# Sample attention inside the prompt heads, and the linear attention's merge under the samples' value products

**Profile.** The page is one execution under the profiler, slowest core; times in us unless marked ns, Lnnn a source line. Parts: engine busy times, 40 slices in busy tenths (PEclk is TensorE's granted clock), DMA queues, the critical chain, the costliest instruction groups (busy, mean ns, idle before and its releaser), DMA issues.

```text
span 1321.3 us, 22578 instructions
## 1 busy us (share of the span) xinstructions
PE 1253.5 (95%) x9576; PEld 1191.6 (90%) x9576; DVE 599.3 (45%) x785; ACT 430.7 (33%) x555; POOL 94.9 (7%) x127
## 2 busy tenths in 40 slices
PE   6999999999999999999798789999999999999895
PEld 6999999999998999998566379999999999999794
DVE  5443422344436585553454262754341233433647
ACT  4322122222234333111563182432222222233534
POOL 7100000000010011120100001000000000001001
PEclk9999999999999999999889689899999999999898
DMA  5222222222132122130422132022222322124201
GB/s 197 91 69 95 71 96 88 96 95 83 41 122 92 49 78 67 51 116 17 156 87 79 63 113 96 1 80 80 87 72 96 103 89 95 59 74 151 69 1 68
DMA packets 40803, 110.16 MB, mean 83 GB/s; under 512 B 4962, under 2 KB 7026, under 8 KB 40610
## 3 DMA queue, kind: packets, MB, share of 16 engines
q1 hardware_dynamic: 38930, 103.13, 23.8%
q0 software_dynamic: 1232, 5.01, 1.1%
q10 hardware_dynamic: 576, 1.08, 0.2%
HBM read 103.57 MB, written 5.64 MB: 83 GB/s over the span
## 4 chain that ended last, share of the span: by engine, by line
PE 88%; ACT 5%; DVE 4%; issue 2%; DMA 1%; SPq 0%; ACTq 0%; DVEq 0%
PE PS L502 67%; PE PS L513 9%; PE PS L758 1%; PE PS L534 1%; ACT w_hi L1030 1%; DVE w_lo L1439 1%; PE PS L904 1%; PE PS L785 1%; PE PS L895 1%; DMA raw<-in_w_in 1%; PE PS L984 1%; PE PS L665 0%; PE PS L927 0%; PE PS L815 0%; PE PS L906 0%
## 5 line engine op out<-in xcount | busy, mean ns | idle before, releaser
L502 PE MATMUL PS<-a_hi,w_hi 128*128 128x272 f32 x1680 | 353.2, 292 | 12.4 <-DVE w_lo L1612 7.7
L502 PE MATMUL PS<-a_lo,w_hi 128*128 128x272 f32 x1680 | 349.9, 290 | 0.0
L502 PE MATMUL PS<-a_hi,w_lo 128*128 128x272 f32 x1680 | 348.0, 288 | 0.0
L502 PEld LDWEIGHTS PS<-a_hi,w_hi 128*128 128x128 f32 x1680 | 265.4, 190 | 17.2 <-issue 11.7
L1439 DVE TENSOR_TENSOR w_lo<-raw,w_hi 128x2048 fp32r<-128x2048 f32 (+3 forms) x95 | 182.9, 1925 | 202.8 <-ACT w_hi L1030 202.8
L502 PEld LDWEIGHTS PS<-a_lo,w_hi 128*128 128x128 f32 x1680 | 266.2, 190 | 0.0
L502 PEld LDWEIGHTS PS<-a_hi,w_lo 128*128 128x128 f32 x1680 | 265.9, 190 | 0.0
L1030 ACT ACTIVATE w_hi<-raw 128x2048 fp32r<-128x2048 f32 (+3 forms) x95 | 151.6, 1596 | 73.7 <-PE PS L502 63.6
L1133 ACT ACTIVATE work<-work 128x544 f32<-128x544 f32 x44 | 29.1, 661 | 326.6 <-DVE work L1537 326.6
L1537 DVE TENSOR_TENSOR work<-PS,rstd 128x544 f32<-128x544 f32 x43 | 31.2, 726 | 211.6 <-PE PS L502 202.7
L502 PE MATMUL PS<-h_hi,w_hi 128*128 128x272 f32 x584 | 121.0, 289 | 0.0
(11 more groups left out here) (388 smaller groups left out, 1577.2 us busy)
## 6 DMA issues: line engine op xcount, KB each, us to landing
raw<-in_f_in SPq DMA_DIRECT2D x86, 512.0 KB, 4.4
raw<-in_f_out SPq DMA_DIRECT2D x32, 384.0 KB, 3.4
raw<-in_f_out SPq DMA_DIRECT2D x32, 320.0 KB, 3.1
raw<-in_w_rest SPq DMA_DIRECT2D x40, 256.0 KB, 2.8
k_pages<-in_cache_sb_k SPq DMA_DIRECT2D x16, 256.0 KB, 2.8
raw<-in_w_out SPq DMA_DIRECT2D x8, 512.0 KB, 4.8
raw<-in_ple_w_gate SPq DMA_DIRECT2D x8, 512.0 KB, 4.3
x<-in_x SPq DMA_DIRECT2D x8, 272.0 KB, 7.1
```

Of the source, the lines that this page charges most:

```text
L502: last = mm(PS[0:width, 4 * quad + 2 * c + half, 0:HALF], wt[:, cols], act[:, k, half * HALF:(half + 1) * HALF], start=(k == 0 and n == 0) ...
```

**Timings so far.**

- median of three runs: 1321.71 us (1320.59 to 1323.2)
- the profiled execution: 1323.19 us, span 1321.3 us, mean granted clock 0.965
- TensorE busy: 1253.5 us, 95% of the span
- VectorE, ScalarE, GpSimd busy: 599.3, 430.7, 94.9 us
- the chain that ended last: PE 88%, ACT 5%, DVE 4%, issue 2%, DMA 1%

**Computes.**

```python
def sb_attend(q, k, v, q_pos, k_pos, bias):
    z = einsum('bqhd,bkhd->bhqk', q, k) * SB_DH ** -0.5 + bias
    valid = k_pos[None, :] < q_pos[:, None]
    log_stay = where(valid, log_sigmoid(-z), 0.0)
    after = cumsum(log_stay, axis=3, reverse=True) - log_stay
    w = where(valid, exp(log_sigmoid(z) + after), 0.0)
    return einsum('bhqk,bkhd->bqhd', w, v)

# prompt: 512 queries and keys; samples: 4 queries each, 256 keys from two
# cached pages of 128 and the 4 new ones

def merge(o_gla, g_out, o_sb, gla_norm, sb_norm, w_out):
    a = rmsnorm(o_gla, gla_norm) * silu(g_out)
    s = rmsnorm(o_sb, sb_norm)
    return concatenate([a, s]) @ w_out
```

**Modification.** The samples' logits, softplus and sums are issued between the later prompt heads instead of behind them, and the pages of keys are spread over more logit units. The mask is added by TensorE (a product of the identity with the mask ahead of the diagonal blocks) and the magnitude is taken by ScalarE. The softplus is split into a high and a low part, and the running sums are two products in the rounded float32 type instead of one in plain float32. Three buffers hold softplus instead of two. The linear attention's tiles are normed between the samples' value products, and the high and low parts of the merged tiles come later in the order of ScalarE and VectorE. The last eight value pages go to other buffers.

```diff
-        sb_s = [scratch(spare[1], 0, [P, 1280]), scratch(extra_flat, 0, [P, 1280])]
+        gone = proj[:, GQ:GQ + 4].rearrange("p k a t -> p (k a t)")
+        sb_s = [scratch(spare[1], 0, [P, 1280]), scratch(extra_flat, 0, [P, 1280]), scratch(gone, 0, [P, 1280])]
+
+        spare_at = (at["out"][0] + 1) % 2
+        h_row = h_hi[:].rearrange("p k t -> p (k t)")
+        sp_low = [w_lo[:, spare_at, 0:1280], w_extra[:, 0:1280], h_row[:, 0:1280]]
+        sp_high = [(work_r[:, 0:512], h_row[:, 1280:2048]),
+                   (work_r[:, 512:1024], w_hi[:, spare_at, 1280:SLOT])]
+        ones_r, tri_r, ident_r, neg_r = [sum_r[:, n, :] for n in range(4)]
...
-        PAGE_UNIT = [(1, 1), (1, 2), (2, 1), (2, 2), (3, 1), (3, 1), (3, 2), (3, 2)]
+        Z_UNITS = [(0, 0, None), (0, 1, None), (0, 2, None), (1, 0, None), (1, 1, 0), (1, 2, 1), (2, 0, None),
+                   (None, None, 2), (2, 1, None), (2, 2, 3), (3, 0, None), (3, 1, None), (3, 2, 4),
+                   (None, None, 5), (None, None, 6), (None, None, 7)]
+        Z_STEP = [(6, 8), (8, 10), (10, 11), (11, 13), (13, 14), (14, 16), (16, 16), (16, 16)]
+        BATCH_UNIT = {b: n for n, (p, u, b) in enumerate(Z_UNITS) if b is not None}
+        PAIR_READY = {p: n + 1 for n, (p, u, b) in enumerate(Z_UNITS) if u == 2}
         raw_free = raw[:, at["out"][0] % 2, :]
         v_page = [k_nat[:, c] for c in range(N_CH)] + [raw_free[:, c * 512:(c + 1) * 512] for c in range(4)] + [
-            spare[1][:, c * 512:(c + 1) * 512] for c in range(4)] + [v_nat[:, c] for c in range(N_CH)]
+            k_pages[:, c, :] for c in range(4)] + [spare[1][:, c * 512:(c + 1) * 512] for c in range(4)]
...
+        HIGHS = [(), (), (), (0, 1), (2, 3), (4,), (5,), (6, 7)]
...
+        def merged(i):
+            return flat(y[:, i]) if i < 4 else decay[i % 2]
...
-                    p_, u_ = PAGE_UNIT[(j - 4) // N_PAGES]
-                    sp.wait_ge(sig["z_full"], 3 * p_ + u_ + 1)
+                    sp.wait_ge(sig["z_full"], BATCH_UNIT[(j - 4) // N_PAGES] + 1)
                     key_page(j)
                 for j in range(DEC_BATCH * N_PAGES):
                     if j == 0:
@@ -422,11 +442,10 @@
                         sp.wait_ge(sig["split_lo"], W0["out"] + 1)
                     elif j == 8:
 
+                        sp.wait_ge(sig["z_full"], len(Z_UNITS))
+                    elif j == 12:
+
                         sp.wait_ge(sig["c_full"], SB_HEADS - 1)
-                    elif j == 12:
-
-                        sp.wait_ge(sig["v_stored"], 16)
-                        sp.wait_ge(sig["o_full"], SB_HEADS // 2)
                     page(v_page[j], a["cache_sb_v"], j, vpage_in[j])
...
+            def z_unit(n):
+
+                p, u, b = Z_UNITS[n]
+                banks_ = unit_banks(n)
                 if n >= 2:
                     pe.wait_ge(sig["z_out"], n - 1)
+                if p is not None:
+                    last = prompt_z(p, u, banks_)
+                if b is not None:
+                    if b == 0:
+                        pe.wait_ge(sig["setup_new"], 1)
+                    last = page_z(b, PS[:, banks_[0], 384:448])
+                last.then_inc(sig["z_full"], 1)
...
+                if u == 0:
+                    for hh in range(2):
+                        mm(PS[:, banks_[hh], :].rearrange("p (j q) -> p j q", j=4), ident_r,
+                           neg_r.unsqueeze(1).broadcast_to([P, 4, P]), start=True, stop=False)
                 for col, j, q0, q1 in blocks:
                     for hh in range(2):
                         r = slice(64 * hh, 64 * hh + 64)
                         last = mm(PS[:, banks_[hh], col:col + q1 - q0], k_[r, j * P:(j + 1) * P], q_[r, q0:q1],
-                                  start=True, stop=True)
-                for at_, b in unit_pages(p, u):
-                    last = page_z(b, PS[:, banks_[at_], 384:448])
-                last.then_inc(sig["z_full"], 1)
+                                  start=u > 0, stop=u > 0 or j == 3)
+                return last
...
             def prompt_sums(h):
 
-                s_ = sb_s[h % 2]
-                pe.wait_ge(sig["sp_ready"], h + 1)
+                parts = [sp_low[h % 3][:, a_:b_] for a_, b_ in ((0, 512), (512, 1280))]
+                pe.wait_ge(sig["sp_low_ready"], h + 1)
                 pe.wait_ge(sig["d_ready"], h)
-                mm(PS[:, 4, :], tri[:], s_[:, 0:512], start=True, stop=True)
-                mm(PS[:, 5, 0:384], tri[:], s_[:, 512:896], start=True, stop=False)
-                mm(PS[:, 5, 0:384], ones[:], s_[:, 128:512], start=False, stop=False)
-                mm(PS[:, 5, 128:384], ones[:], s_[:, 896:1152], start=False, stop=False)
-                mm(PS[:, 5, 256:384], ones[:], s_[:, 1152:1280], start=False, stop=True)
-                mm(PS[:, 6, 0:384], tri[:], s_[:, 896:1280], start=True, stop=False)
-                mm(PS[:, 6, 0:256], ones[:], s_[:, 256:512], start=False, stop=False)
-                mm(PS[:, 6, 128:256], ones[:], s_[:, 1152:1280], start=False, stop=False)
-                mm(PS[:, 6, 256:384], ones[:], s_[:, 384:512], start=False, stop=True).then_inc(sig["c_full"], 1)
+
+                def both(out, mask, at_, n, start=False, stop=False):
+                    for i, (diag, rest) in enumerate((sp_high[h % 2], parts)):
+                        src = diag[:, at_:at_ + n] if at_ < 512 else rest[:, at_ - 512:at_ - 512 + n]
+                        last = mm(out, mask, src, start=start and i == 0, stop=stop and i == 1)
+                    return last
+
+                both(PS[:, 4, :], tri_r, 0, 512, start=True, stop=True)
+                both(PS[:, 5, 0:384], tri_r, 512, 384, start=True)
+                both(PS[:, 5, 0:384], ones_r, 128, 384)
+                both(PS[:, 5, 128:384], ones_r, 896, 256)
+                both(PS[:, 5, 256:384], ones_r, 1152, 128, stop=True)
+                both(PS[:, 6, 0:384], tri_r, 896, 384, start=True)
+                both(PS[:, 6, 0:256], ones_r, 256, 256)
+                both(PS[:, 6, 128:256], ones_r, 1152, 128)
+                both(PS[:, 6, 256:384], ones_r, 384, 128, stop=True).then_inc(sig["c_full"], 1)
...
-            pairs = SB_HEADS // 2
-            for p, u in ((0, 0), (0, 1), (0, 2), (1, 0)):
-                prompt_z(p, u)
-            pe.wait_ge(sig["setup_new"], 1)
-            prompt_z(1, 1)
-            for p in range(pairs):
-                prompt_sums(2 * p)
-                if p + 1 < pairs:
-                    prompt_z(p + 1, 2)
-                if p:
-                    prompt_out(p - 1)
-                prompt_sums(2 * p + 1)
-                if p + 2 < pairs:
-                    prompt_z(p + 2, 0)
-                    prompt_z(p + 2, 1)
-            prompt_out(pairs - 1)
-
+            def sample_z():
+
+                for p in range(4):
+                    last = mm(PS[0:N_SAMPLE, 7, 0:256].rearrange("p (b k n) -> p k b n", b=DEC_BATCH, k=4)[:, p],
+                              flat(proj[:, SK + p])[:, SEQ:T], q_block[:, p], start=True, stop=True)
+                last.then_inc(sig["zs_full"], 1)
+
+            def sample_sums():
+
+                pe.wait_ge(sig["z_out"], len(Z_UNITS))
+                pe.wait_ge(sig["sp_ready"], SB_HEADS + 2)
+                new = slice(0, N_SAMPLE)
+                mm(PS[:, 0, :], tri[:], s_past, start=True, stop=False)
+                mm(PS[:, 0, 0:256], ones[:], s_past[:, 256:512], start=False, stop=False)
+                mm(PS[:, 0, 0:256], ones[new, :], s_new, start=False, stop=False)
+                mm(PS[:, 0, 256:512], ones[new, :], s_new, start=False, stop=True)
+                mm(PS[new, 1, 0:256], tri[new, new], s_new, start=True, stop=True).then_inc(sig["c_full"], 1)
+
+            for n in range(Z_STEP[0][0]):
+                z_unit(n)
+            for h in range(SB_HEADS):
+                prompt_sums(h)
+                if h == 7:
+                    sample_sums()
+                    prompt_out(3)
+                elif h % 2 == 0 and h:
+                    prompt_out(h // 2 - 1)
+                for n in range(*Z_STEP[h]):
+                    z_unit(n)
+                if h == 5:
+                    sample_z()
 
             n_pages = DEC_BATCH * N_PAGES
-            for p in range(4):
-                last = mm(PS[0:N_SAMPLE, 7, 0:256].rearrange("p (b k n) -> p k b n", b=DEC_BATCH, k=4)[:, p],
-                          flat(proj[:, SK + p])[:, SEQ:T], q_block[:, p], start=True, stop=True)
-            last.then_inc(sig["zs_full"], 1)
-
-            pe.wait_ge(sig["d_ready"], SB_HEADS)
...
+            sample_values(0)
+            head_sum(0)
+            head_sum(1)
+            sample_values(1)
+            head_sum(2)
+            sample_pick()
+            for i in range(3, KD):
+                head_sum(i)
             product("out", 4, 2, KD, A, a_tiles(2), loop=1, end=3)
...
+            def soft_part(h):
+
+                act.wait_ge(sig["z_out"], PAIR_READY[h // 2])
```

(230 more changed lines are left out.)

41 lines of the change are left out of this document (10 added, 31 removed).

**After the run.** Run time went down by 2.7%.

The changed kernel takes 1286.95 us (median of four runs, 1285.14 to 1289.12) against 1322.08 us before: a ratio of 0.9731, 95% interval 0.9717 to 0.9746, so 2.7% faster, 35 us. The traced execution took 1287.73 us, its span is 1285.7 us, and TensorE is busy for 96% of it at a mean granted clock of 0.975.

A forecast was written before the change was run, and what follows sets the result against it. TensorE was taken to bound the kernel nearly everywhere except 636 to 775 us, where engines wait in turn. Gains there of 5 + 12 + 8.5 less 1.5 and 1 make 23 us: 1299 us, range 1285 to 1312 us.

The forecast's parts named there:

- what is given back: Output product after the norms: it waits for its late operands, so about 1 us of the gain is lost again.
- Samples hidden under the heads: Last exponent to first value product: samples' logits, softplus and sums moved under heads 5 to 7, 20 us to about 8.
- Pace of the heads: Eight prompt heads: 8 us each instead of 9.4, about 6 us more for later start and sample work; 5 us gained.
- The shorter sums: Prompt heads' running sums: two rounded float32 products taken as the shorter way on TensorE; not sized alone.
- Value products: Samples' value products, at a clock of 0.61: they get three norm sums between them, 1.5 us lost.
- Norms: Sample outputs' copy to last norm sum: half of these norms now run under the value products, 8.5 us gained.
- The way to the other side: ScalarE's absolute value needs another table, two loads of about 1.3 us a head: some 30 us lost, 1329 us; slower: 0.08.

**Why the prediction was right, and where it was not.**

The forecast was 1299 us, 1285 to 1312 us, and faster; measured were 1286.95 us. Direction and range held, the range by 2 us: the sum was 23 us and the gain is 35. By the trace the forecast was short by 5.3 us in the heads, 2.3 us in the samples, 3.4 us in the value products and 1.2 us in the norms, and long by 0.5 us in what is given back. Nearly all the errors lie on one side, so that the range held is partly luck.

**The main cause.** Before the change, TensorE, VectorE and ScalarE took turns in three places around the stick-breaking attention; the change puts other work under those turns or takes them away. Behind them TensorE's clock then stays up (1.00 granted in the samples' value products, before 0.60); within the heads it did not rise (0.84, before 0.87). The largest single share is the samples' logits, softplus and sums, which stood bare behind the eighth head: with them alone put back there the kernel took 1300.17 us, 13.2 us more. With the linear attention's norms alone put back behind the value products it took 1292.01 us, 5.1 us more, and with the running sums alone put back to one plain float32 product 1291.11 us, 4.2 us more; these two are not far above the doubt of such a difference. With all three put back it took 1313.06 us, so together they are worth 26 us (the singles add up to 22.5), and some 10 us remain. In the traces 5.9 us of these lie up to the last head's exponent and 2.4 us each in the value products and the norms behind it. Softplus made ready early is worth as much as the first: with the magnitude also back on VectorE, behind the subtraction and the splitting of the projection's weight, the eight heads took 5.9 us more (68.7 instead of 62.8 us) and the kernel 1325.19 us, 12 us more, of which some 3 us were that variant's own later start. The 2.4 us in each of the last two stretches stay with softplus late, so they are not its doing.

**Samples hidden under the heads: right, a little small.** Forecast was that 20 us between the last head and the first value product fall to 8, 12 us won. They fell to 5.5, 14.3 us won, and the heads paid 1 us for the sample work between them (59.1 us with it, 58.1 us without).

**Pace of the heads: the step that failed.** Forecast were 8 us a head and 6 us more for a later first sum and the sample work, so a last exponent 5 us earlier; it came 10.3 us earlier. The 6 us were right (5.5 us later first sum, 1 us of sample work). The pace was mis-sized: 7.3 us a head (58.1 us for eight without the sample work, before 75.0). The forecast took the engines' own loads as the measure and allowed something for waiting in turn; it missed one particular turn. Before, the magnitude of a head came behind the subtraction of the head two earlier on the same engine, and once also behind the splitting of the projection's weight. The chain of waits before the change, at that place:

```profile
677.21 1.80 ACT w_hi L1030
...
681.25 1.50 DVE hold_w L1842
...
682.77 1.28 ACT hold_w L1291
684.07 1.28 ACT hold_w L1293
...
688.47 2.05 PE PS L904 x2
```

Splitting, magnitude, exponential and logarithm of the fifth head follow each other, and only then comes VectorE's subtraction for the fourth: 14.6 us after the third's (672.14 to 686.78 us), in the changed kernel 10.8 us. TensorE's next sums wait for it (1.4 us) and begin at half the clock. ScalarE now does magnitude, exponential and logarithm ahead. With plain sums put back and softplus left early, TensorE waited for nothing from the first to the last sum. Putting softplus late again cost the heads 5.9 us, about what the forecast had missed; that it is the same 5.9 us is not shown. A second order can matter as well: with the three parts put back and the samples' key pages bunched, two batches to a head, two of six executions took 10 us more than the others, and in the traced one the eight heads took 75.3 us, with softplus early.

VectorE's work was also cheaper than assumed, 5.7 us a head instead of 6.2. Its timeline in the changed kernel, for one head:

```profile
660.80 1.48 DVE L1889 SCALAR_TENSOR_TENSOR proj<-proj 128x1280 f32<-128x1280 f32 x1
662.32 0.43 DVE L1896 CAST work_r<-proj 128x512 fp32r<-128x512 f32 x1
662.66 0.55 DVE L1897 CAST h_hi<-proj 128x768 fp32r<-128x768 f32 x1
664.06 0.69 DVE L1909 TENSOR_TENSOR proj<-proj,PS 128x512 f32<-128x512 f32 x1 [0.85 <-PE PS L940]
664.66 0.95 DVE L1910 TENSOR_TENSOR proj<-proj,PS 128x768 f32<-128x768 f32 x1
665.53 0.69 DVE L1902 TENSOR_TENSOR h_hi<-proj,work_r 128x512 fp32r<-128x512 f32 x1
666.13 0.95 DVE L1902 TENSOR_TENSOR h_hi<-proj,h_hi 128x768 fp32r<-128x768 f32 x1
```

The high part, a copy of 768 columns, takes 0.55 us, the subtraction of as many 0.95 us; the forecast had put copies and subtractions at like size, and counted two passes of 1.5 us where one is left. The Trainium skill (VectorE: DVE Perf Modes, "The perf-mode tier table (the rule you actually need)") has a float32 copy between SBUF tiles at twice the rate of a two-tensor operation. The trace agrees: from 512 to 768 columns the copy grows by 0.12 us, the subtraction by 0.26 us.

**The shorter sums: taken as the shorter way, rightly, and left unsized.** They save 1.8 us a head at full clock (2.8 instead of 4.6 us), and the kernel keeps 4.2 us of it: the rest went into new waits of 4.5 us for VectorE's low part, and into a lower clock in the heads (0.84, with plain sums 0.96), with half-clock sums in three heads where with plain sums only the first head's ran slow.

**Value products: wrong sign.** Forecast was 1.5 us more, at the old clock of 0.61, as three norm sums go between them. They took 1.9 us less: TensorE is busy for 5.3 of the 5.5 us ahead of them (before 10.5 of 20 us), and the granted clock in them is 1.00; with the samples' work put back behind the heads they took 14.0 us instead of 10.6, at 0.75.

**Norms: right in size.** Forecast 8.5 us won, read from the traces 9.7 us (18.7 to 9.0). The forecast called TensorE nearly idle there; it was busy for 10.7 of 18.5 us, but with 8 us of waits for ScalarE's squares. About 2 us of the 9.7 stay with the norms put back (16.9 us for them alone, 16.3 us with all three parts); the late high and low parts, which remain in those kernels, may be why. And the 1 us that the forecast gave back is 1.5 us, for another reason: the output product's first 4 us run at half the clock, before the change its first 0.6 us.

**The way to the other side did not come.** The rival was that the absolute value needs a table of its own, with two table loads a head. ScalarE's timeline has no table load between the first logits and the last norm (the last one ends at 634.6 us), and the eight passes take 1.27 us each on average. The Trainium skill (ScalarE: Activation LUTs, "Table sets: the hidden batching unit") has the absolute value as a filler in every table set; the trace agrees.

What stays open: how much of the late high and low parts, of the mask on TensorE and of the spread of the key pages is in the 10 us of the rest. The first two were not tried alone, and with the key pages bunched the executions of one kernel lie 10 us apart.

**What to carry to other kernels.**

Where three engines pass a tile round, look at the chain of waits for what the tile waits for in each engine's program order, and not only at how busy the engines are: a step that needs only old data should be issued ahead of the step that waits. A serial tail of small operations is well laid under a loop that is already bound elsewhere; here that cost the loop 1 us and won 13. Count TensorE's clock in the price of a wait: what is behind it can run slow as well, so hiding a wait can be worth more than its length. Behind 13 us of turns half of the value products took 5.5 us instead of 2.8, and behind a wait of 3.7 us a head's sums 4.85 us instead of 2.8. It isn't so behind every wait: in the kernel before, the sums behind a wait of 1.7 us ran at full clock.

**What the runs showed of the hardware.**

TensorE's granted clock fell also where the engine is shown busy without a gap, behind long runs of the small page products (128x8). The changed kernel, from the sixth head's sums to the seventh's (busy us and count of PE, PEld, DVE, ACT and POOL, granted clock, DMA share, GB/s):

```profile
693.00:695.80 2.80, 2.80 (x21) 2.71 (x21) 1.83 (x4) 2.65 (x3) 0.00 (x0) 1.00 0.44 159
695.80:699.80 4.00, 4.00 (x33) 3.98 (x33) 3.97 (x5) 2.66 (x4) 0.00 (x0) 0.85 0.97 321
699.80:705.80 6.00, 6.00 (x29) 5.57 (x30) 3.62 (x8) 2.20 (x5) 0.00 (x0) 0.53 0.86 324
```

The second window holds two batches of page products, the third the sample logits and the sums of a head, at little over half the clock: the sums take 4.97 us instead of 2.8. It isn't certain to happen: with the running sums put back to plain float32 the same two batches were followed by sums at full clock (1.00 granted). In one execution of the kernel with all three parts put back and the key pages bunched (1323.8 us, where the same program also took 1313.27 us) it happened in two heads in a row; the first of them:

```profile
684.00:688.00 4.00, 4.00 (x30) 3.11 (x28) 2.79 (x3) 2.33 (x4) 0.00 (x0) 0.86 0.12 10
688.00:692.00 4.00, 4.00 (x17) 3.60 (x17) 0.00 (x0) 0.69 (x2) 0.00 (x0) 0.50 0.32 121
692.00:696.00 4.00, 4.00 (x8) 2.06 (x7) 0.00 (x0) 3.90 (x5) 0.00 (x0) 0.50 0.84 252
```

So a busy share of 100% does not mean that TensorE runs at its full clock, and one execution can differ by 10 us from another of the same program.
